# Sparse attention: softmax weights scaled while they are turned, by a product with a diagonal of reciprocal sums

## What was changed

The multiplication of the exponentials by the reciprocal sums is taken out. VectorE makes the reciprocals alone; GpSimd multiplies the identity by them, one 128x128 diagonal for each map of the unit (four for n = 1, two for n = 2 and 3, one for the units of the last tokens). TensorE turns a block of weights by a matmul with the diagonal as its moving side in place of the transpose. The diagonals lie in three places used in turn, which are free in this stage. The copy of the units n = 3 from PSUM goes from ScalarE to VectorE, and the high parts and rests of the outputs are spread over the units 16 to 25.

```diff
+    def dsa_scale(v):
+        at = v % 3
+        return pt.rearrange("p a b -> p (a b)")[:, 512:1024] if at == 2 else sq_flat[:, 512 * at:512 * at + 512]
+    def dsa_scaled(v):
+        m = 1 if DSA_UNITS[v][0] is None else 4 if DSA_UNITS[v][1] == 1 else 2
+        return dsa_scale(v)[:, 0:m * P].rearrange("p (m t) -> p m t", m=m), stat[:, v % 4, 8:8 + m].rearrange("p (m o) -> p m o", o=1), [P, m, P]
...
-    HIGH_UNITS = {(None, 1): (0, 4), **{(p, 3): (p, p + 1) for p in range(4, 7)}}
+    HIGH_AT = {16: 0, 17: 1, 18: 2, 19: 3, 20: 4, 22: 5, 25: 6}
...
                 pe.wait_ge(S["a_pt"], DA_N + v)
                 if p is None:
                     for j, (_, kj) in enumerate(TILES):
-                        last = nc.tensor.transpose(psum[0:kj, 4 + j // 4, j % 4 * P:(j % 4 + 1) * P], dsa_prob(v, 0)[:, j * P:j * P + kj], ident[:, :])
+                        last = mm(psum[0:kj, 4 + j // 4, j % 4 * P:(j % 4 + 1) * P], dsa_prob(v, 0)[:, j * P:j * P + kj], dsa_scale(v)[:, 0:P], start=True, stop=True)
                 else:
                     for part in dsa_maps(v):
-                        for _, c, b, at in part:
+                        for i, c, b, at in part:
                             for j in range(at.start, at.stop, P):
-                                last = nc.tensor.transpose(psum[:, 4 + c, j:j + P], dsa_prob(v, c)[:, j:j + P], ident[:, :])
+                                last = mm(psum[:, 4 + c, j:j + P], dsa_prob(v, c)[:, j:j + P], dsa_scale(v)[:, i * P:(i + 1) * P], start=True, stop=True)
...
+        def dsa_diagonals():
+            for v in range(len(DSA_UNITS)):
+                out, scale, shape = dsa_scaled(v)
+                pool.wait_ge(S["a_rec"], v + 1)
+                if v >= 3:
+                    pool.wait_ge(S["a_tr"], DA_N + v - 2)
+                g.tensor_tensor(out, ident[:, :].rearrange("p (m t) -> p m t", m=1).to_broadcast(shape), scale.to_broadcast(shape), ALU.mult).then_inc(S["a_prob"], 1)
+                if v - 1 in HIGH_AT:
+                    output_rest(HIGH_AT[v - 1])
+            output_rest(6)
+            output_rest(7)
...
             if n == S_DSAO:
-                output_rests(8)
+                dsa_diagonals()
...
             def copy(v):
                 p, n = DSA_UNITS[v]
+                if n == 3:
+                    return
                 act.wait_ge(S["a_tr"], DA_N + v + 1)
...
-            def normalise(v):
-                p, n = DSA_UNITS[v]
-                maps = [(0, 0, None, slice(0, T2))] if p is None else [m for part in dsa_maps(v) for m in part]
+            def reciprocals(v):
+                m = dsa_scaled(v)[2][1]
                 ve.wait_ge(S["a_exp"], DA_N + v + 1)
-                st.link(V.reciprocal(stat[:, v % 4, 8:8 + len(maps)], stat[:, v % 4, 4:4 + len(maps)]))
-                for i, c, _, at in maps:
-                    x = dsa_prob(v, c)[:, at]
-                    last = V.tensor_scalar(x, x, stat[:, v % 4, 8 + i:9 + i], None, ALU.mult)
-                last.then_inc(S["a_prob"], 1)
+                V.reciprocal(stat[:, v % 4, 8:8 + m], stat[:, v % 4, 4:4 + m]).then_inc(S["a_rec"], 1)
+
+            def copy(v):
+                ve.wait_ge(S["a_tr"], DA_N + v + 1)
+                ve.wait_ge(S["a_pv"], values_done(v - 2) - (v - 2 in LAST_AT))
+                V.tensor_copy(pt2[:, v % 2, :, :], psum[:, 4:6, :]).then_inc(S["a_pt"], 1)
...
+            reciprocals(0)
             dsa_soft(2)
             for v in range(N + 2):
-                if v < N:
-                    normalise(v)
+                if v + 1 < N:
+                    reciprocals(v + 1)
                 if v + 3 < N:
                     dsa_soft(v + 3)
                 if v - 3 in LAST_AT:
                     out_last(v - 3)
                 if v >= 2:
                     out(v - 2)
+                if v < N and DSA_UNITS[v][1] == 3:
+                    copy(v)
```

More of the change, by code:

```diff
@@ L296, in build @@
     sq = sb("sq", [P, 2, T2])
+    sq_flat = sq.rearrange("p a t -> p (a t)")
     hn_hi_flat, hn_lo_flat = (x.rearrange("p k t -> p (k t)") for x in (hn_hi, hn_lo))
@@ L383, in build @@
                 r_done x1_done
-            rope_in rope_read rope_done v_ch v_tr v_tok a_sc a_max a_exp a_prob a_tr a_pt a_pv a_o
+            rope_in rope_read rope_done v_ch v_tr v_tok a_sc a_max a_exp a_rec a_prob a_tr a_pt a_pv a_o
             hd_sq hd_sum hd_var hd_std hd_tr o_last_tr o_last_hi o_last hd_done res_done u_evac conv_done silu_done a_ready
@@ L1169, in low_sum, with output_rest @@
             g.dma_start(split_at(n)[1], ins["weights"][n], accum_op=ALU.add).then_inc(lo_summed[w_turn(n)[0]], 16)
[L1171 to L1175, removed]
+        def output_rest(k):
+            pool.wait_ge(S["o_hi"], 8 + k + 1)
+            g.tensor_tensor(o_lo[:, k, :], oT[:, k, :], o_hi[:, k, :].bitcast(F32), ALU.subtract).then_inc(S["o_split"], 1)
+        def dsa_diagonals():
[9 more added lines that the diff above has]
+            output_rest(7)
         def rope_sums(i):
@@ L1377, in copy, with high @@
                     A(pt2[:, v % 2, :, 0:w], psum[:, 4:6, 0:w], ACT.Copy).then_inc(S["a_pt"], 1)
[L1379 to L1383, removed]
+            def high(p):
+                act.wait_ge(S["a_o"], outputs_done(max(DSA_UNITS.index((p, 3)), LAST_AT[1])))
+                A(o_hi[:, p, :], oT[:, p, :], ACT.Copy).then_inc(S["o_hi"], 1)
             N = len(DSA_UNITS)
@@ L1389, in dsa_attention @@
                 copy(v)
-                if v >= 3 and DSA_UNITS[v - 3] in HIGH_UNITS:
-                    high(*HIGH_UNITS[DSA_UNITS[v - 3]])
-            high(7, 8)
+                if v in HIGH_AT:
+                    high(HIGH_AT[v])
+            high(7)
         def ffn(i, v, s_up):
```

## The computation

```python
def dsa_attention(h, w_in, idx_k_norm, w_o, cos, sin, n_keys):
    ...
    def block(start):
        ...
        s = jnp.einsum('bqhd,bqjhd->bhqj', qb, ks).astype(f32)
        s = jnp.where(valid[:, None], s, -jnp.inf)
        p = jax.nn.softmax(s, axis=-1)
        return jnp.einsum('bhqj,bqjhd->bqhd', p.astype(vs.dtype), vs)
    o = sweep_blocks(block, T)
    return o.reshape(B, T, DSA_QKV) @ w_o
```

## The kernel as it stood

| what | before |
| --- | --- |
| median of three runs | 1745.6 us |
| the profiled execution's own time | 1744.83 us |
| span of the profiled execution | 1743.0 us |
| busy share, TensorE matmul / VectorE / ScalarE / GpSimd | 97% / 52% / 37% / 20% |
| the chain that ended last, TensorE's share | 91% |
| transposes at L737: first and last start, number | 1238.2 to 1306.4 us, 160 |
| VectorE scalings at L1703, five shapes together | 8.3 + 8.0 + 4.9 + 3.8 + 1.0 = 26.0 us |
| ScalarE copies at L1377, 128x1024 and 128x768 | 8 of 1025 ns, 16 of 803 ns |

### One profiled run, no edit

How to read it: one execution, slowest core, us unless ns; L and a number is a source line. 1 busy time by engine, 2 the same in 40 slices (tenths; PEclk the granted TensorE clock), 3 DMA queues, 4 the chain that set the end, 5 groups by cost and what they waited for, 6 DMA issues and landing times.

```text
span 1743.0 us, 32563 instructions
## 1 busy us (share of the span) xinstructions
PE 1689.9 (97%) x14063; PEld 1521.7 (87%) x14063; DVE 914.9 (52%) x1808; ACT 652.8 (37%) x1123; POOL 354.9 (20%) x466
## 2 busy tenths in 40 slices
PE   7999999989999899999999999999999999999997
PEld 3777779779988699999999999799769999999887
DVE  5458873453355645565551114898782555656002
ACT  3455534352155543222222223322773322222223
POOL 0001112002211022222222222343012222222221
PEclk9999999999999999999999999999999999999999
DMA  8531110237963268989888999699306889888996
GB/s 312 198 121 60 50 50 4 74 64 181 225 139 76 50 148 191 183 181 182 185 179 191 195 197 204 152 208 211 74 2 146 183 180 184 183 184 184 197 205 156
DMA packets 81647, 265.37 MB, mean 152 GB/s; under 512 B 11632, under 2 KB 15472, under 8 KB 81376
## 3 DMA queue, kind: packets, MB, share of 16 engines
q0 software_dynamic: 59040, 214.98, 58.2%
q1 hardware_dynamic: 18448, 42.52, 7.2%
q10 hardware_dynamic: 4016, 5.78, 1.2%
HBM read 251.44 MB, written 2.10 MB: 145 GB/s over the span
## 4 chain that ended last, share of the span: by engine, by line
PE 91%; DVE 4%; DMA 2%; ACT 2%; issue 1%; ACTq 0%; SPq 0%; POOL 0%; DVEq 0%
PE banks L669 21%; PE banks L670 21%; PE banks L671 21%; PE banks L2025 4%; PE banks L2027 3%; PE banks L2026 3%; PE banks L2320 3%; PE banks L806 1%; PE banks L737 1%; PE banks L721 1%; PE banks L759 1%; PE banks L844 1%; DMA ring<-in_weights 1%; PE banks L1080 1%; DMA w_lo<-in_weights 1%
## 5 line engine op out<-in xcount | busy, mean ns | idle before, releaser
L669 PE MATMUL banks<-hn_hi,w_hi 128*128 128x264 f32 (+2 forms) x2168 | 624.8, 288 | 4.4 <-DMA w_lo<-in_weights 3.6
L670 PE MATMUL banks<-hn_lo,w_hi 128*128 128x264 f32 (+2 forms) x2168 | 617.2, 285 | 0.0
L671 PE MATMUL banks<-hn_hi,w_lo 128*128 128x264 f32 (+2 forms) x2168 | 616.3, 284 | 0.0
L1217 ACT ACTIVATE w_lo<-w_hi 128x1024 fp32r<-128x1024 f32 x202 | 214.1, 1060 | 719.4 <-DMA w_hi<-in_weights 711.1
L669 PEld LDWEIGHTS banks<-hn_hi,w_hi 128*128 128x128 f32 x2168 | 409.3, 189 | 16.7 <-issue 12.2
L670 PEld LDWEIGHTS banks<-hn_lo,w_hi 128*128 128x128 f32 x2168 | 410.5, 189 | 0.6 <-issue 0.2
L671 PEld LDWEIGHTS banks<-hn_hi,w_lo 128*128 128x128 f32 x2168 | 408.2, 188 | 0.3
L1162 POOL DMA_DIRECT2D w_hi<-in_weights x205 | 113.8, 556 | 879.7 <-PE banks L671 796.6
L1169 POOL DMA_DIRECT2D w_lo<-in_weights x205 | 184.0, 900 | 168.6 <-ACT w_lo L1217 121.2
L669 PE MATMUL banks<-a_hi,w_hi 128*128 128x264 f32 (+1 forms) x506 | 160.7, 318 | 1.6 <-DVE u_in L1766 0.8
L670 PE MATMUL banks<-a_lo,w_hi 128*128 128x264 f32 (+1 forms) x506 | 160.7, 318 | 0.0
(11 more groups left out here) (455 smaller groups left out, 2729.4 us busy)
## 6 DMA issues: line engine op xcount, KB each, us to landing
w_hi<-in_weights POOLq DMA_DIRECT2D x205, 512.0 KB, 5.1
w_lo<-in_weights POOLq DMA_DIRECT2D x205, 512.0 KB, 7.2
ring<-in_weights SPq DMA_DIRECT2D x48, 512.0 KB, 4.4
arena<-arena ACTq DMA_DIRECT2D x64, 66.0 KB, 5.3
arena<-arena SPq DMA_DIRECT2D x64, 66.0 KB, 4.4
arena<-in_gate_w SPq DMA_DIRECT2D x8, 512.0 KB, 3.6
h<-in_xT SPq DMA_DIRECT2D x2, 1024.0 KB, 6.5
arena<-in_alibi SPq DMA_DIRECT2D x1, 1024.0 KB, 6.0
```

Of the source, the lines that this page charges most:

```text
L669: mm(o, w[0][:, j, :], x[0][:, k, lo:hi], start=first, stop=False)
L670: mm(o, w[0][:, j, :], x[1][:, k, lo:hi], start=False, stop=False)
L671: ins_ = mm(o, w[1][:, j, :], x[0][:, k, lo:hi], start=False, stop=last)
L1217: nc.scalar.activation(split_at(n)[1], split_at(n)[0].bitcast(F32), ACT.Copy, scale=-1.0).then_inc(S["w_negated"], 1)
```

## A guess before measuring

The prediction took TensorE to set the pace of the sparse attention stage: 18 us for 160 blocks as fp32 products, plus 1 us for the last tokens, less 2.5 us of recovered waits, gave +16.5 us, 1762 us, range 1756 to 1767.

## Timing with the edit

Change in run time: +0.98%.

The kernel after took 1762.83 us (median of five runs, 1762.01 to 1766.72), the kernel before 1745.6 us (five runs, 1743.25 to 1748.15) beside it. The ratio is 1.0098 with a 95% interval of 1.0083 to 1.0114: slower by about 17 us, the interval being 14.5 to 19.9 us.

A forecast was written before the change was run, and what follows sets the result against it.

The forecast's parts named there:

- TensorE paces this stage: Sparse attention stage: TensorE sets the pace, 8.03 us between units of 512 keys without a gap, ScalarE and VectorE beside it.
- VectorE's scalings off the path: Sparse attention stage: the removed scalings kept VectorE busy for 26 us, off the chain of waits.
- The price of a block: Turned blocks on TensorE: 0.22 us as an fp32 product against 0.11 us transposed, adding 18 us over 160 blocks.
- the ten blocks of the last tokens: Units of the last tokens: their turned blocks as fp32 products add 1 us more.
- The term of 19 us: TensorE's added time for fp32 products in place of transposes: 18 us for 160 blocks and 1 us for the last tokens.
- The time that comes back: Recovered waits in the stage: 1.1 us in its second half, about 1 at its end, under 1 at its start; 2.5 us.
- GpSimd off the path: 26 diagonals on GpSimd, 1.3 us for 512 columns and 0.65 for 256, asked a unit ahead, so not waited for.
- The sum: Whole kernel: 18 + 1 - 2.5 = +16.5 us, 1762 us.
- The rival: Turned blocks: products with a diagonal run at 0.11 us a block, kernel ends at 1743 us; chance of faster 0.03.

## Afterwards

### Why the prediction was right

The cause of the slowdown is TensorE's time for an fp32 product in place of a transpose. A block here is 128x128 weights, and the stage is measured from the first scores of 512 keys ahead of it to the first output product. With the transposes put back alone (which leaves the weights unscaled), and every diagonal still built and waited for, the kernel took 1742.7 us for the 1762.8 us of the change; with the transposes made products alone, and nothing else of the change, it took 1763.9 us for 1746.3.

- That TensorE paces this stage, with VectorE's scalings off the path: right but for the start. Before, a round of three units took 8.03 us with no gap between its pieces; after, 10.44 us, again without one. What ScalarE and VectorE shed (7 and 15 us of busy time in the stage) buys only the end of a few waits. The scalings were not wholly off the path: at the start of the stage two pieces of them, 1.01 and 0.76 us, stood in the chain before, and TensorE waited 1.8 us for them.
- The price of a block, read from the products of an earlier layer (0.22 us, two instructions each) against 0.11 us for a transpose: right, and a little small. The eight blocks of a unit went from 1.02 to 1.98 us and six blocks from 0.80 to 1.53 us, so a block costs 0.12 us more, not 0.11. Over 160 blocks that is 19.2 us for the 18 forecast, and the ten blocks of the last tokens took 1.4 us (two pieces of 1.41 us for two of 0.70) instead of 1 us. The term of 19 us was so mis-sized by 1.4 us: with the products taken out and everything else kept, it measured 20.4 us. The step that was off is the price of a block as the difference of two slopes, one of them half the difference of two rounded lengths and the other the whole of one; an error of 0.01 us a block is 1.6 us here. Whether the missing 0.01 us is such rounding or a small cost of each piece of six or eight blocks, lengths given to 0.01 us do not tell.
- The time that comes back, forecast as 2.5 us: the rest of the change without the products shortened the stage from 74.4 to 71.9 us, 2.5 us. Its parts were 0.9 us at the start, 1.1 us where a round had taken 9.17 us, and 0.4 us at the end, where 1.1 us in the middle, about 1 at the end and under 1 at the start were named. That the total came out at 2.5 us is in part luck: the end gave less than was named, and the start had to give only 0.4 us for the sum and gave 0.9. Which of the three (no scalings, copies on VectorE, output parts spread) brings which part was not tried singly. The end gave less than thought, since the four units there have no scores beside the copy: the copy stands bare in the chain, and moving it from ScalarE (1.03 us) to VectorE (1.24 us) cost 0.35 us in two traces.
- GpSimd off the path: right. Its diagonals took 1.05 and 0.61 us (forecast 1.3 and 0.65), and with each built twice the middle of the stage stayed at 70.79 us to the hundredth; only the start grew, by 0.9 us, where the first unit waited. The 19 us of work so added to GpSimd left the median 3.1 us later, of which the stage has that 0.9 us and the rest is not explained.

The sum was +16.5 us and 1762 us; the stage's trace gives 20.4 - 2.5 = +17.9 us, and the timed runs +17 us (interval 14.5 to 19.9) and 1762.8 us. Runs of one kernel spread by 5 us and more, so that the forecast lies within 1 us of the median is luck. The rival, a product with a diagonal at the transposes' rate, which would have made the kernel faster, did not come about: the 16 instructions for a unit's eight blocks show that each such product runs as two instructions, whether the moving side is a diagonal or the plain identity.

Why two instructions cost what they do can be set beside an instruction on rounded fp32 data. TensorE's timeline of the kernel after, in the output product:

```profile
1325.70 0.28 PE L681 MATMUL banks<-o_lo,w_hi 128*128 128x258 f32 x1
...
1325.82 0.28 PE L682 MATMUL banks<-o_hi,w_lo 128*128 128x258 f32 x1
...
1325.94 0.29 PE L680 MATMUL banks<-o_hi,w_hi 128*128 128x258 f32 x1
```

These start 0.12 us apart for 258 columns, 0.465 ns a column. A product of the change takes (1.98 - 1.53) / 2 = 0.225 us for 128 columns, 1.76 ns a column, 3.8 times as much, at a granted clock of 1.00 of its full speed (the level of 2.4 GHz) in the whole stage, before and after. The Trainium skill, page "FP8 and Floating Point Precision", section "TensorE Precision Notes", says that true FP32 takes four passes through the array; the 3.8 is near that for this shape. It is no test of it, as the two instructions differ in columns (128 and 258) as well as in data. Nor is 0.225 us the price of every fp32 product of this kernel: those with the values, with the same 128 columns but 64 columns of weights in place of 128, are 16 instructions in 1.02 us and 12 in 0.81, so (1.02 - 0.81) / 2 = 0.105 us a product, under half of 0.225. Why is not shown. The transpose takes (1.02 - 0.80) / 2 = 0.11 us for the same data. The Trainium skill, page "TensorE: Matmul & The Clock Gate", section "Terms", calls the transpose mode four times faster for FP32; here a block turned in that mode was 2.0 times as fast as by a product (0.11 against 0.225 us), and the measurement decides.

### What to carry to other kernels

Folding a scaling into a transpose by a product with a diagonal is not free in fp32: it trades work of VectorE, for which TensorE waited only 1.8 us in the whole stage, for double the TensorE time of each block, 0.12 us each here, and TensorE was the engine that set the pace. Price it by the spacing of products of the same type and shape elsewhere in the same trace (fp32 products with 64 columns of weights took 0.105 us, those with 128 took 0.225), not by the mean length of one instruction (280 ns for a transpose, 282 for half a product). The rest of such a change, measured alone, may be the part worth having: without the products it was 2.5 us faster in the stage, though the run that showed it left the scaling out, and a kernel that keeps both was not tried.

### What was not expected of the hardware

GpSimd took less than its one row in the profile before (1344 ns for 528 columns) had suggested: 614 ns for 128x256 and about 1045 ns for 128x512 with both operands broadcast (2.4 and 2.0 ns a column), against 2.5 ns a column for that row, a subtraction of two full tiles. With 402 ns for 128x128 the three diagonals lie on a line, an estimate of 0.19 us and 1.67 ns a column, so scaling a row down by its columns alone misses the fixed part. A PSUM to SBUF copy of 128x1024 f32 took VectorE 1225 ns and ScalarE 1025 ns, so where a copy is bare in the chain, the engine with more room is not the faster one.
